# A hybrid attention and pooling block on 8 cores: the loads of the keys' weights moved ahead, and the keys' root mean square applied to the scores

## The diff under test

- The load of each K tile from K2 to K15 is issued ahead of the own tiles that stand before it (LOADS); TensorE's order has four more G tiles ahead of the last K tile, one behind each of K11 to K14 in addition.
- The keys are rotated without having been divided by their root mean square; its reciprocal (g, now two buffers) multiplies the scores on VectorE, into probs, before the row maximum. ScalarE's Square after each Exp of the keys is gone, and VectorE squares in its place.
- The sums of squares of the halo's rows are formed from the squares of x that are added up anyway (x_edge), by one more small matmul; ScalarE's squaring of the halo and its own root are gone.
- On ScalarE the copy of Q and its square come ahead of the split of K8, and the split of K9 comes behind the logarithm and the exponential of round 1; on VectorE the steps of a round are reordered accordingly.

The diff, without the declarations of semaphores and some removed helpers:

```diff
@@
     own = [("Q", k) for k in range(KT)] + [("P", k) for k in range(KT)] + [("U", k) for k in range(KT)]
-    own += [("G", k) for k in range(3)] + [("W", 0), ("W", 1)] + [("G", k) for k in range(3, KT)]
+    own += [("G", k) for k in range(7)] + [("W", 0), ("W", 1)] + [("G", k) for k in range(7, KT)]
     pool_out = [("O", s, half) for half in range(2) for s in range(H)]
-    between = [0, 0, 0, 2] + [5] * 5 + [4] * 7
+    between = [0, 0, 0, 2] + [5] * 5 + [4] * 2 + [5] * 4 + [4]
     order = []
@@
 E0 = LAST_K + RAW
-X_AFTER = {}
+
+
+def load_order():
+
+    order = list(range(STEPS))
+    for T in range(1, K_TILES - 1):
+        order.remove(K_AT[T + 1])
+        order.insert(order.index(K_AT[T]) + 1 if T < ROUNDS else order.index(K_AT[T] + 1), K_AT[T + 1])
+    return order
+
+
+LOADS = load_order()
+LOAD_AT = {n: m for m, n in enumerate(LOADS)}
 D_SLOTS, XT_SLOTS, X_SLOTS, Z_SLOTS, XS_LOADS = 4, 8, 7, 4, 4
@@
 
-SLOT = [slot_of(n) for n in range(STEPS)]
+SLOT = [slot_of(LOAD_AT[n]) for n in range(STEPS)]
 
@@
         sq, chain_at = fixed("sq", [P, 2, SEQ])
-        g, _ = fixed("g", [P, 2, SEQ])
         kn, _ = fixed("kn", [P, 2, SEQ])
         rot, rot_at = fixed("rot", [P, 2, SEQ])
-        halo_sq, _ = fixed("halo_sq", [P, D], at=chain_at)
         o_sb, _ = fixed("o_sb", [P, NB], at=chain_at)
-        out_sb, _ = fixed("out_sb", [P, 2, NB], at=chain_at + 4096)
+        out_sb, _ = fixed("out_sb", [P, 2, NB], at=rot_at)
+        g, _ = fixed("g", [P, 2, 2, SEQ])
+        x_edge, _ = fixed("x_edge", [P, HROWS])
         k_hi, k_at = fixed("k_hi", [P, 2, SEQ], F32R)
...
@@
 
-            return raw_in[SLOT[n]], 16 * len([m for m in range(1, n + 1) if SLOT[m] == SLOT[n]])
+            return raw_in[SLOT[n]], 16 * len([m for m in LOADS[1:LOAD_AT[n] + 1] if SLOT[m] == SLOT[n]])
 
@@
             def load_tile(n):
-                before = [m for m in range(n) if SLOT[m] == SLOT[n]]
+                before = [m for m in LOADS[:LOAD_AT[n]] if SLOT[m] == SLOT[n]]
                 if before and ORDER[before[-1]][0] == "K":
                     sp.wait_ge(w_lo_ready, splits(ORDER[before[-1]][1]))
                 elif before:
                     sp.wait_ge(w_used, before[-1] + 1)
-                elif n >= E0:
+                elif LOAD_AT[n] >= E0:
                     sp.wait_ge(w_used, LAST_K + 1)
@@
                     load_tile(at(3))
+            load_tile(at(4))
             load_tile(at(3, 1))
-            load_tile(at(4))
             sp.dma_start(lam[:, :, :], t["lam"]).then_inc(lam_in, 16)
             load_tile(at(3, 2))
             sp.dma_start(consts[:, 0:C_COS], t["consts"][:, 0:C_COS]).then_inc(consts_in, 16)
-            for n in range(at(4, 1), STEPS):
+            for n in LOADS[LOAD_AT[at(3, 2)] + 1:]:
                 load_tile(n)
@@
                     sp.dma_start(halo[0:HROWS, :], t["x_halo"]).then_inc(halo_in, 16)
-                if n == E0 + 12:
+                if n == V_AT[0] - 4:
                     load_xs(0)
@@
                     mm(ps[:, bank, b:b + 1], x_acc[:, b * P:(b + 1) * P], ones[:, 0:1], True, True)
+                pe.wait_ge(x_edged, 1)
+                mm(ps[0:HROWS, bank, ST:ST + 1], x_edge[:, :], ones[:, 0:1], True, True)
                 for half in range(2):
-                    last = mm(half_rows(half)[:, bank, ST:ST + 1], x_acc[:, 0:OWN], ones[:, 0:1], True, True)
+                    last = mm(half_rows(half)[:, bank, ST + 1:NS], x_acc[:, 0:OWN], ones[:, 0:1], True, True)
                 last.then_inc(x_summed, 1)
@@
                     turn_y()
-                if n == at(15, 17):
+                if n == at(15, 13):
                     score(6)
                     score(7)
-                if n == at(15, 21):
+                if n == at(15, 18):
                     attend(6)
                     attend(7)
-                if n == at(15, 22):
+                if n == at(15, 19):
                     turn_ga()
...
@@
                 act.wait_ge(k_mean, 2 * r + 2)
-                if r:
-                    act.wait_ge(k_ready, r)
-                chain(nc.scalar.activation(g[:, :, :], sq[:, :, :], ACT.Ln))
-
-            def k_exp():
-                chain(nc.scalar.activation(g[:, :, :], g[:, :, :], ACT.Exp, scale=-0.5))
-                nc.scalar.activation(rot[:, :, :], g[:, :, :], ACT.Square).then_inc(k_rstd, 1)
+                if r >= 2:
+                    act.wait_ge(s_scaled, 2 * r - 2)
+                chain(nc.scalar.activation(g[:, r % 2], sq[:, :, :], ACT.Ln))
+
+            def k_exp(r):
+                nc.scalar.activation(g[:, r % 2], g[:, r % 2], ACT.Exp, scale=-0.5).then_inc(k_rstd, 1)
 
@@
                 act.wait_ge(max_ready, h + 1)
-                if h >= 2:
-                    act.wait_ge(at_done, h - 1)
-                ins = nc.scalar.activation(probs[:, h % 2, :], ps[:, scratch(f"s{h}")[0], :], ACT.Exp,
+                ins = nc.scalar.activation(probs[:, h % 2, :], probs[:, h % 2, :], ACT.Exp,
                                            bias=neg_max[:, h % 2:h % 2 + 1], accum_out=row_sum[:, h % 2:h % 2 + 1])
@@
             rstd(slice(0, NS), 1)
+            k_log(0)
+            k_exp(0)
             split_hi(6)
-            k_log(0)
-            k_exp()
+            k_high(0)
             split_hi(7)
-            k_high(0)
-            square_halo()
-            split_hi(8)
             copy_own(Q_BANK, 0, AT["Q", KT - 1], 0)
             q_square()
-            split_hi(9)
+            split_hi(8)
             k_square(1)
             q_norm()
-            rstd(slice(ST, ST + 1), 2)
+            q_high()
             k_log(1)
-            q_high()
-            k_exp()
+            k_exp(1)
+            split_hi(9)
             split_hi(10)
...
@@
 
+            def copy_edge():
+
+                dve.wait_ge(x_added, KT - 1)
+                nc.vector.tensor_copy(x_edge[:, 0:HALO], x_acc[:, SEQ - HALO:SEQ])
+                nc.vector.tensor_copy(x_edge[:, HALO:HROWS], x_acc[:, 0:OWN + HALO]).then_inc(x_edged, 1)
+
             def lam_sums():
                 dve.wait_ge(lam_in, 16)
                 chain(tt(lam_prod[:, :, :], lam[:, 0:2], lam[:, 2:4], ALU.mult))
                 nc.vector.reduce_sum(lam_sum, lam_prod[:, :, :], AX_X).then_inc(lam_summed, 1)
+                dve.wait_ge(lam_summed, 1)
 
@@
                 ts(ms[:, 0:ST], ps[:, bank, 0:ST], 1.0 / D, EPS, ALU.mult, ALU.add)
-                chain(ts(ms[:, ST + 1:NS], ps[:, bank, ST:ST + 1], 1.0 / D, EPS, ALU.mult, ALU.add))
+                ts(ms[0:HROWS, ST:ST + 1], ps[0:HROWS, bank, ST:ST + 1], 1.0 / D, EPS, ALU.mult, ALU.add)
+                chain(ts(ms[:, ST + 1:NS], ps[:, bank, ST + 1:NS], 1.0 / D, EPS, ALU.mult, ALU.add))
                 dve.sem_inc(mean_ready, 1)
...
@@
                 dve.wait_ge(k_rstd, r + 1)
-                newton(g[:, :, :], sq[:, :, :], rot[:, :, :], g[:, :, :])
-
-            def k_norm(r):
-                tt(kn[:, :, :], kn[:, :, :], g[:, :, :], ALU.mult).then_inc(k_normed, 1)
-                dve.wait_ge(k_normed, r + 1)
+                root = g[:, r % 2]
+                chain(tt(sq[:, :, :], sq[:, :, :], root, ALU.mult))
+                chain(stt(out=sq[:, :, :], in0=sq[:, :, :], scalar=-0.5, in1=root, op0=ALU.mult, op1=ALU.mult))
+                chain(stt(out=root, in0=sq[:, :, :], scalar=1.5, in1=root, op0=ALU.add, op1=ALU.mult))
 
             def k_partner():
                 chain(nc.vector.stream_shuffle(rot[:, :, :], kn[:, :, :], ROPE_PARTNER))
 
-            def k_cos():
+            def k_cos(r):
+                dve.wait_ge(k_squared, r + 1)
                 chain(tt(kn[:, :, :], kn[:, :, :], coskw[:, :].unsqueeze(1).to_broadcast([P, 2, SEQ]), ALU.mult))
@@
                 dve.wait_ge(scored, h + 1)
-                nc.vector.reduce_max(neg_max[:, h % 2:h % 2 + 1], ps[:, scratch(f"s{h}")[0], :], AX_X, negate=True
+                if h >= 2:
+                    dve.wait_ge(at_done, h - 1)
+                bank = scratch(f"s{h}")[0]
+                tt(probs[:, h % 2, :], ps[:, bank, :], g[:, h // 2 % 2, h % 2, :], ALU.mult).then_inc(s_scaled, 1)
+                dve.wait_ge(s_scaled, h + 1)
+                dve.sem_inc(read_out[bank], 1)
+                nc.vector.reduce_max(neg_max[:, h % 2:h % 2 + 1], probs[:, h % 2, :], AX_X, negate=True
                                      ).then_inc(max_ready, 1)
 
             def combine_rows(h):
                 dve.wait_ge(exp_done, h + 1)
-                dve.sem_inc(read_out[scratch(f"s{h}")[0]], 1)
                 chain(nc.vector.reciprocal(row_inv[:, h % 2:h % 2 + 1], row_sum[:, h % 2:h % 2 + 1]))
@@
                 add_squares(k)
+            copy_edge()
             lam_sums()
+            k_partner()
             x_means()
             eps_means()
             split_lo(5)
             k_means(0)
             scaled_ident()
             tables()
+            k_root(0)
+            k_cos(0)
+            k_sin()
+            k_rotated()
```

(51 more changed lines are left out.)

## The program it belongs to

```python
h = rms_norm(x, norm_w)
q, k, v, g_a, u_p, g_p = jnp.split(h @ w_in, [A, 2*A, 3*A, 4*A, 4*A + P], axis=-1)   # A = P = 1024
q, k = rope_partial(rms_norm(q, q_norm_w)), rope_partial(rms_norm(k, k_norm_w))      # per 64 columns
p = softmax(q @ k.T / sqrt(64))                      # two maps per head
a = p[0] - lam * p[1]                                # lam from four small vectors
attn = rms_norm(a @ v, subln_w) * (1 - lam_init)
pool = (grouped centred means of u_p, minus u_p) @ w_pool * pool_scale
mixed = concatenate([attn * silu(g_a), pool * silu(g_p)])
out = x + mixed @ w_out
```

## Baseline

| | |
|---|---|
| time, median of 3 (lowest, highest) | 332.66 us (330.74, 361.02) |
| the profiled execution's own time | 330.63 us |
| its span on the slowest core (all cores) | 328.8 us (321.3 to 328.8) |
| mean granted TensorE clock of the cores | 0.943 to 0.957 of full speed |
| TensorE matmul busy | 300.6 us, 91% |
| VectorE, ScalarE busy | 143.3 us (44%), 102.0 us (31%) |
| read from HBM | 78.82 MB, 241 GB/s over the span |
| chain that ended last, by engine | PE 73%, DMA 19%, DVE 3%, ACT 2% |

### Profiler output for the unedited kernel

How to read it: one execution, slowest core, us unless ns; L and a number is a source line. 1 busy time by engine, 2 the same in 40 slices (tenths; PEclk the granted TensorE clock), 3 DMA queues, 4 the chain that set the end, 5 groups by cost and what they waited for, 6 DMA issues and landing times.

```text
span 328.8 us, 3867 instructions; the slowest of 8 cores (321.3 to 328.8 us)
## 1 busy us (share of the span) xinstructions
PE 300.6 (91%) x1500; PEld 185.6 (56%) x1500; DVE 143.3 (44%) x214; ACT 102.0 (31%) x160; POOL 18.3 (6%) x23
## 2 busy tenths in 40 slices
PE   2899999990966998999999999999989999999996
PEld 2678656440811654667577676433457777777331
DVE  2699615295025649711566310495313333331100
ACT  4798101515104511526533310503521111110200
POOL 3494000000000000000000000000000000000000
PEclk9998999886696997999999999988999999999999
DMA  6999999999043382936547557799999999999501
GB/s 154 312 260 276 321 269 355 320 328 336 30 137 121 129 293 90 297 91 251 183 159 286 158 176 257 200 310 329 335 334 341 335 295 305 350 333 351 209 9 55
DMA packets 23153, 79.59 MB, mean 242 GB/s; under 512 B 2704, under 2 KB 3344, under 8 KB 22544
## 3 DMA queue, kind: packets, MB, share of 16 engines
q1 hardware_dynamic: 23136, 79.36, 74.5%
HBM read 78.82 MB, written 0.52 MB: 241 GB/s over the span
## 4 chain that ended last, share of the span: by engine, by line
PE 73%; DMA 19%; DVE 3%; ACT 2%; SPq 1%; issue 0%; DVEq 0%
PE ps L352 73%; DMA raw<-in_w_tiles 12%; DMA e_raw<-in_w_tiles 7%; ACT w_hi L664 2%; DVE w_lo L917 1%; SPq L294 1%; SPq L301 1%; DVE small L1077 0%; DVE g L999 0%; DVE rot L998 0%; DVE kn L1055 0%; ACT sq L727 0%; DVE pool_gate L1116 0%; DVE attn_gate L1118 0%; ACT pool_gate L805 0%
## 5 line engine op out<-in xcount | busy, mean ns | idle before, releaser
L352 PE MATMUL ps<-xt_hi,w_hi 128*128 128x512 f32 x128 | 43.9, 426 | 6.2 <-ACT w_hi L670 4.8
L352 PE MATMUL ps<-raw,own_h 128*64 128x512 f32 x168 | 43.5, 651 | 0.0
L352 PE MATMUL ps<-xt_lo,w_hi 128*128 128x512 f32 x128 | 42.1, 412 | 0.6 <-DVE xt_lo L928 0.6
L352 PE MATMUL ps<-xt_hi,w_lo 128*128 128x512 f32 x128 | 42.0, 411 | 0.0
L917 DVE TENSOR_TENSOR w_lo<-raw,w_hi 128x1024 fp32r<-128x1024 f32 x15 | 18.3, 1223 | 39.4 <-ACT w_hi L664 39.3
L352 PEld LDWEIGHTS ps<-xt_hi,w_hi 128*128 128x128 f32 x128 | 25.1, 205 | 18.4 <-ACT w_hi L670 5.1
L1129 DVE TENSOR_SCALAR z_st<-ps,vecs 128x512 f32<-128x512 f32 x16 | 12.0, 750 | 45.0 <-PE ps L352 45.0
L664 ACT CAST w_hi<-raw 128x1024 fp32r<-128x1024 f32 x15 | 15.7, 1045 | 49.5 <-DMA raw<-in_w_tiles 49.5
L352 PEld LDWEIGHTS ps<-xt_lo,w_hi 128*128 128x128 f32 x128 | 25.6, 201 | 7.0 <-DVE xt_lo L928 1.4
L352 PEld LDWEIGHTS ps<-xt_hi,w_lo 128*128 128x128 f32 x128 | 25.5, 200 | 6.3 <-DVE w_lo L917 0.8
L352 PE MATMUL ps<-at_hi,xs_hi 128*128 128x512 f32 x64 | 26.6, 416 | 0.0
(11 more groups left out here) (143 smaller groups left out, 353.1 us busy)
## 6 DMA issues: line engine op xcount, KB each, us to landing
raw<-in_w_tiles SPq DMA_DIRECT2D x95, 512.0 KB, 9.2
e_raw<-in_w_tiles SPq DMA_DIRECT2D x34, 512.0 KB, 19.3
xt_raw<-in_x_cols SPq DMA_DIRECT2D x16, 256.0 KB, 5.7
xs_raw<-in_x_slices SPq DMA_DIRECT2D x4, 1024.0 KB, 23.1
halo<-in_x_halo SPq DMA_DIRECT2D x1, 640.0 KB, 21.6
raw<-in_w_first SPq DMA_DIRECT2D x4, 128.0 KB, 5.3
consts<-in_consts SPq DMA_DIRECT2D x1, 512.0 KB, 14.5
x_own<-in_x_own SPq DMA_DIRECT2D x1, 512.0 KB, 22.2
```

Source lines behind the costliest of these rows:

```text
L352: return nc.tensor.matmul(dst, lhs, rhs, start=start, stop=stop, skip_group_check=True)
```

## Timing with the edit

The edit saved 5.9% of the run time.

The changed kernel takes 311.53 us in the median of four runs (310.60 to 312.83); the kernel before, 331.70 us beside it (330.66 to 361.02). The ratio is 0.9405, 95% interval 0.9345 to 0.9464: 6% faster. That lies in the predicted range of 311 to 325 us, near its lower end; the gain is 20.2 us where 15.5 was forecast.

The account below looks back on a forecast made before the run. TensorE was taken to set the end, busy 300.6 of 328.8 us. Waits of 15.7 plus 5 us of low clock made 21, less 4 to 6 for new waits: about 15.5 off 332.7, so 317 us, between 311 and 325.

Parts of the forecast that it names:

- lets go of both twice over: TensorE's waits of 7.5 and 6.4 us: K tiles come five tiles sooner, and Q's copy and the squares leave the splits.
- K8's split holds the copy: TensorE's longest wait, 7.5 us for Q's copy: ScalarE lists K8's split ahead, whose tile lands only at 80.3 us.
- the second wait: TensorE's 6.4 us for the squares of the keys, standing behind the split of K9 on ScalarE; expected to go.
- the low clock goes with the waits: Stretches at clock 0.64 and 0.66 behind the two long waits: about 5 us lost, back if the clock follows the waits.
- New waits: First attention product: some 3 us instead of 1.0, from the scores' multiplication and round 1's root ahead of the row maxima.
- Own tiles late: Own tiles arrive one tile later while DMA is full until 80 us; counted among the costs against the gain.
- the strongest way to no gain: Until 80 us full DMA delivers own tiles too late and TensorE starves, ending at about 328 us; within 2% had 0.10.
- the 4 to 6 us taken back: Allowance against the gain for new waits: the scores' factor and root, later own tiles, and halo loads holding SyncE.
- Behind the last K tile: End of the kernel: same work but for four G tiles moved ahead; no effect expected.
- forecast 15.7: TensorE's idle time in four waits, 15.7 us together, all counted as able to go.

## Afterwards

### Why the prediction was right, and where it was not

**The main cause.** The kernel gained because two waits of TensorE on ScalarE went away: on the slowest core 7.5 us for the copy of Q and 6.4 us for the squares of the keys, on average of the cores 6.8 and 5.8 us. In both, ScalarE held the work that TensorE wanted behind a split of a weight tile that had not landed. The earlier loads of the keys' tiles are enough for that by themselves: with them alone, put into the kernel before, the mean span of the undisturbed cores (here and below those whose mean clock was 0.95 or more, over all runs of a kernel) fell from 324.2 to 302.9 us, by 21.3 us; the whole change brought it to between 305.5 and 306.4. All the rest of the change without the loads brought 310.2. So both ways lift the waits, and their gains don't add up, as the prediction said of the two waits ("lets go of both twice over").

**What holds back the copy of Q.** The prediction read one holder, K8's split. ScalarE on the slowest core of the kernel before:

```profile
78.03 0.19 ACT L686 ACTIVATION_READ_ACCUMULATOR halo_sq<-halo 80x1 f32 x1
80.31 1.04 ACT L664 CAST w_hi<-raw 128x1024 fp32r<-128x1024 f32 x1 [2.09 <-DMA raw<-in_w_tiles]
81.26 0.58 ACT L699 COPY stack<-ps 128x512 f32<-128x512 f32 x1
```

TensorE wanted the copy from 74.4 us on. The halo's squares were through at 78.2, and the copy started at 81.26, so K8's split accounts for 3.0 of the 7.5 us, and what stands ahead of it for the rest. With nothing but the splits of K8 and K9 moved back in the lists of the kernel before, TensorE still waited 6.0 us on core 4, which had waited 5.6 us before (there it had come later, at a lower clock): the rounded keys of round 0 and the halo's squares were done only at 75.8 us there. They in turn hang on the splits of K6 and K7, which waited 8.8 and 6.0 us for their own tiles. That is why earlier loads reach further than a move of one split. So the step "K8's split holds the copy" had less than half of the first wait's cause; the second wait went with the move of the two splits, as predicted. ScalarE and VectorE work their lists in order here: in the lines above the copy starts only at the end of the split that waited for its tile. That agrees with the Trainium skill, "PSUM — Partial Sum Buffer", section "Engine vs sequencer instructions", which calls these queues strictly first in, first out.

**The clock.** The prediction put about 5 us on the low clock behind the two waits and expected them back. What the low clock cost is counted here in windows of one microsecond, as busy time multiplied by the missing share of the granted clock. Between 60 and 120 us, behind the two waits, the kernel before lost 4.8 us per core at or near 1.2 GHz: that is the size that was forecast. With the loads moved alone nothing of it was left. In the changed kernel 1.4 us were, behind its new wait for the combine matrix. Over the whole span this loss fell from 6.0 to 3.5 us per core, as another stretch had come at about 212 us (below). So the step "the low clock goes with the waits" held, and the changed kernel gave some of it back.

The busy time fell by more, 7.7 us, for a reason that the prediction didn't have. The kernel before also stood at a granted clock of 0.81, between the two levels, in stretches on every core; here two of the slowest core's:

```profile
21.00:37.00 16.00, 16.00 (x61) 0.82 0.97 265
63.00:74.00 11.00, 11.00 (x42) 0.81 0.99 324
```

(TensorE alone: stretch, length, busy, clock, DMA share, GB/s.) By the same count it lost 7.7 us per core there, and the changed kernel 0.2 us. The matmuls themselves were slowed less than the clock says: two of them took 0.525 us there against 0.455 at full clock, which is 13% of the time and not 19%, so an estimate of the loss is 5.5 us. With the 2.5 us of the low clock that adds up to the 7.7 us of busy time.

These 5.5 us are not simply a gain of the change. The kernel before ran on another chip with a mean clock of mostly 0.96 to 0.98 instead of 0.94 to 0.96, and its mean span was 324.4 us, within 1 us of the 325.3. A likely reason is that most of this slow work lay ahead of a wait whose end a DMA sets: a faster TensorE would only have waited longer for its tile. This is not shown for the kernel before. In one execution of it with the two splits moved, core 0 stood at 0.81 from 20 to 176 us, and core 4 did not: core 0 was busy for 19.7 us longer, but its span was only 13.1 us longer, and the 6.0 us that core 4 waited for the copy of Q were missing on it. Why the clock stood at 0.81 in these stretches is open, as they begin at 21 us on the slowest core, where both kernels do much the same.

**New waits.** The prediction expected about 3 us at the first attention product in place of 1.0 us, and measured were 2.5 us on every core. The size was right, the reason was not. It named the multiplication of the scores and the root of round 1, listed just ahead of the row maxima; but the root stood there before as well, and the multiplication stayed in place when the wait went (below in this paragraph). What was new is that ScalarE splits K9 only behind that round's logarithm and exponential, so that VectorE waits 3.15 us for it ahead of the root. With that one split put back the wait was 0.5 to 1.2 us, 1.6 us less in the mean and about as short as in the kernel before (at most 1.3 us), and the mean span fell from 305.5 to 302.2 us, by 3.3 us. By the count above, in one execution of each, the loss at or near 1.2 GHz between 100 and 120 us fell from 1.5 to 0.8 us per core, and that behind 120 us from 0.9 to 0.2: with the 1.6 us, some 3 us. With both splits put back, the kernel was at 301.0 us. So the move of K9's split, meant to shorten a chain, made the changed kernel slower than it need be.

**Own tiles late, and the strongest way to no gain.** TensorE waited 2.7 us for own tiles on the slowest core and 0.7 to 1.8 us on the seven others, on the slowest at 35 to 52 us; the 4 to 6 us taken back in all for new waits fits with this and the combine matrix. DMA was full until 90 us, and yet TensorE, which ran through from 60 to 104 us, did not starve. That way did not come about.

**Behind the last K tile.** The prediction expected nothing there but the same work, and this step missed. In the changed kernel TensorE waited for a tile of O at about 212 us, 2.0 us on the slowest core, and six of the eight cores had a stretch near 1.2 GHz behind it: 1.4 us lost per core between 200 and 240 us, against 0.2 in the kernel before and 0.4 with the loads moved alone. Which part of the change makes this wait was not tried.

**The sum.** Idle time: forecast 15.7 less 4 to 6, some 10.7 us; measured 10.8. Busy time: forecast 5, measured 7.7, of which 2.5 are the low clock that was meant (4.8 behind the two waits before, less what new waits brought back) and the rest the clock of 0.81. Together 18.4 us of mean span, and 20.2 us between the medians, against 15.5. So the forecast of the busy time came near by luck in part: its named source gave half, and another one more than made up for it. On the other chip, where the kernel before had the higher mean clock, the mean span fell by 18.9 us; how that divides no trace shows.

What was not tried alone: the halo's sums from x's, the scaling of the scores, and the four G tiles moved ahead. Together with the splits at their old places they made 1.9 us (302.9 with the loads alone, 301.0 with all but the splits' move), which is little more than these means are sure to.

### What to carry to other kernels

When an engine with an in-order list prepares streamed weights and also serves the matmul engine's short chains, a late tile delays whatever is listed behind its split. Read not only the item next to the wait but the whole queue ahead of it: moving the load repairs all of it at once, moving one item only what it passes. Once the tiles are early, reordering the list around late ones gives nothing more and can create a wait of its own; and a wait on the matmul engine can cost more than its length, with the slower clock behind it (1.6 us less of waiting gave 3.3 us here). Busy time saved ahead of a wait that a DMA ends may be worth little until that wait is gone.

### What the runs showed of the hardware that was not expected

- A granted clock of 0.81, between the two levels, in all eight cores of the kernel before, in stretches of 5 to 21 us that began on several cores at nearly the same time (at 216 or 217 us on all of them), and for some 160 us in single pairs of cores on another chip. There a run took 333.85 us whose undisturbed cores were through after 310.7 to 312.9 us. One pair of matmuls begins 0.525 us behind the pair before it at that clock, and 0.455 us behind it at full clock.
- A wait of 2.5 us is followed on five of the cores by 4 to 8 us near 1.2 GHz and on three by none. One of the three kept a mean clock of 1.000 over the whole span, and it was the fastest with 302.3 us, while the slowest took 311.0. Such stretches cost the cores of this execution between 0 and 6.6 us of busy time (by the count above), which is much of what spreads their spans.
